# A hybrid decoder step on one core: NSA row maxima from paired 64-row products, a block pattern written on the chip, and one low part of the MLP weights made later

**Profile.** How to read it: one execution, slowest core, us unless ns; L and a number is a source line. 1 busy time by engine, 2 the same in 40 slices (tenths; PEclk the granted TensorE clock), 3 DMA queues, 4 the chain that set the end, 5 groups by cost and what they waited for, 6 DMA issues and landing times. The chain is left out here.

```text
span 3194.4 us, 55262 instructions
## 1 busy us (share of the span) xinstructions
PE 3082.8 (97%) x22268; PEld 2932.0 (92%) x22268; DVE 1820.7 (57%) x2685; ACT 1090.3 (34%) x1953; POOL 1622.7 (51%) x1044
## 2 busy tenths in 40 slices
PE   8999989899999999999999999999989999999998
PEld 8999968899999999998889788788869999999998
DVE  5973167626655586666201255665554755577676
ACT  5320155323433443342100234333331433343335
POOL 5444223545777777775412022111125577778775
PEclk9999999899999999999999999899999999999999
DMA  5122232231444564433241331200161344464441
GB/s 158 40 83 69 78 60 61 68 108 45 144 145 145 179 202 136 142 132 122 85 124 31 89 83 35 49 6 6 32 201 53 107 140 146 150 223 146 141 138 70
DMA packets 343281, 333.44 MB, mean 104 GB/s; under 512 B 72957, under 2 KB 261903, under 8 KB 342612
## 3 DMA queue, kind: packets, MB, share of 16 engines
q1 hardware_dynamic: 339308, 329.09, 33.2%
q10 hardware_dynamic: 3720, 0.83, 0.2%
HBM read 225.24 MB, written 95.83 MB: 101 GB/s over the span
## 5 line engine op out<-in xcount | busy, mean ns | idle before, releaser
L2408 PE MATMUL ps<-u_r,wslots_r 128*128 128x272 f32 x5400 | 700.1, 289 | 3.0 <-issue 2.5
L2408 PEld LDWEIGHTS ps<-u_r,wslots_r 128*128 128x128 f32 x5400 | 686.9, 189 | 4.1 <-issue 3.5
L2408 PE MATMUL ps<-hn_r,wslots_r 128*128 128x272 f32 x2856 | 516.4, 290 | 5.5 <-DVE early L2704 4.8
L2408 PE MATMUL ps<-low_r,wslots_r 128*128 128x272 f32 x2544 | 473.9, 288 | 1.9 <-issue 1.9
L2408 PEld LDWEIGHTS ps<-hn_r,wslots_r 128*128 128x128 f32 x2856 | 420.5, 190 | 6.1 <-issue 6.1
L2751 DVE TENSOR_TENSOR xT<-xT,ps 128x544 f32<-128x544 f32 x448 | 314.5, 715 | 174.4 <-PE ps L2408 174.0
L2408 PEld LDWEIGHTS ps<-low_r,wslots_r 128*128 128x128 f32 x2544 | 379.4, 189 | 2.0 <-issue 2.0
L2634 POOL TENSOR_TENSOR wslots_r<-rawm,wslots_r 128x512 fp32r<-128x512 f32 x154 | 237.8, 1548 | 82.2 <-ACT wslots_r L2521 81.9
L1874 PE MATMUL ps<-hn_r,wslots_r 128*128 128x364 f32 (+1 forms) x1360 | 266.0, 328 | 0.7 <-DVE Z L2077 0.7
L1874 PEld LDWEIGHTS ps<-hn_r,wslots_r 128*128 128x128 f32 x1360 | 229.4, 188 | 4.8 <-issue 1.8
L2634 POOL TENSOR_TENSOR wslots_r<-wslots,wslots_r 128x512 fp32r<-128x512 f32 x120 | 180.0, 1500 | 92.5 <-ACT wslots_r L2521 92.5
(11 more groups left out here) (780 smaller groups left out, 6176.4 us busy)
## 6 DMA issues: line engine op xcount, KB each, us to landing
hidden_rows<-early SPq DMA_DIRECT2D x160, 272.0 KB, 2.1
u<-hidden_rows SPq DMA_DIRECT2D x56, 544.0 KB, 4.2
low<-hidden_rows SPq DMA_DIRECT2D x32, 544.0 KB, 5.2
hidden_rows<-hn SPq DMA_DIRECT2D x64, 272.0 KB, 2.1
rawm<-in_w_down SPq DMA_DIRECT2D x64, 256.0 KB
raw<-in_w_in_even SPq DMA_DIRECT2D x28, 512.0 KB, 4.3
rawm<-in_w_up SPq DMA_DIRECT2D x56, 256.0 KB
hn<-hidden_rows SPq DMA_DIRECT2D x24, 544.0 KB, 4.2
```

The lines of the kernel that those rows point to most:

```text
L2408: m = pe.matmul(acc(i)[:, c], r32(w), r32(moved[:, qw * c:qw * (c + 1)]), start=start, stop=stop, skip_group_check=True)
```

**Starting point.**

| what | before |
|---|---|
| median time | 3190.34 us |
| profiled execution, its time and its span | 3196.28 us, 3194.4 us |
| PE busy | 3082.8 us (97%) |
| DVE busy | 1820.7 us (57%) |
| ACT busy | 1090.3 us (34%) |
| POOL busy | 1622.7 us (51%) |
| granted TensorE clock, mean | 0.981 |
| NSA, 2120 to 2160 us: PE, DVE, ACT busy | 39.71, 23.30, 13.98 us; clock 1.00 |
| NSA products of `maxima` for the selected and window branches (L4123) | 160 pieces, 58.2 us busy, 377 ns mean; 88 of them have 512 columns, 24 each 384, 256 and 128 |
| DVE reductions of these pieces (L4328) | 160, 88.3 us busy, 565 ns mean |
| mLSTM sample state, two loads of 512 KB, issued from 394.40 us | 7.1 us to landing |
| block pattern, one load of 256 KB, issued at 396.05 us | 9.7 us to landing |
| DVE `x_sum` in the first MLP (L2691, first 12) | 771 ns shortest, 772 ns median, 1885 ns longest |

**Task.**

```python
# layer 0, mLSTM: per sample sequence the state c (64 x 128 per head) enters the read-out
num = einsum('btsh,bshv->bthv', s, vc) + a_inter[..., None] * einsum('bthd,bhdv->bthv', qc, c)
# layer 1, NSA prompt: three softmax branches (compressed, selected, window), 8 query heads in 2 KV groups, head dim 64
def masked_softmax(logits, mask):
    lg = where(mask, logits, NEG_BIG)
    p = exp(lg - max(lg, axis=-1, keepdims=True)) * mask
    return p / maximum(sum(p, axis=-1, keepdims=True), 1e-30)
p_s = masked_softmax(einsum('bqgrd,bgqkd->bgrqk', q, ks) * scale + bias_s, (dist_s >= 0)[:, :, None])
p_w = masked_softmax(einsum('bqgrd,bkgd->bgrqk', q, kw) * scale + bias_w, mask_w)
# each layer's MLP
u = maximum(hn @ w_up[layer], 0)
x = x + (u * u) @ w_down[layer]
```

**Patch.**

- NSA, units 2 to 15, selected and window pieces: the low keys are left out of the product that gives the maximum. The contraction has 64 rows. Even pieces use the rows of the group, odd ones the other 64 rows, for which the high keys are copied there by four new DMAs (`KM`, in a free part of `Q`). Two pieces are issued one behind the other into the two banks, and then their bias products; both are dealt to the same step. The first two units, and the far and compressed pieces, stay as they were.
- mLSTM: the block pattern is written by two memsets of GpSimd in place of a DMA.
- MLP, both layers: GpSimd makes the low part of the first seven-product weight only after VectorE has made the last of its first 12 operand sums.

```diff
@@ mLSTM, sync
-            sp.dma_start(blocks, bass.AP(tensor=I["c_blocksample"].tensor, ...)).then_inc(s["blocks"], 16)
@@ mLSTM, gpsimd
+            step("no_block", E.memset(blocks, 0.0))
+            own_tokens = bass.AP(tensor=blocks.tensor, offset=blocks.offset, ap=[blocks.ap[0], [NS + NT, NB], [1, NT]])
+            step("blocks", E.memset(own_tokens, 1.0))
             need(dve_, ("qa", NC))
-            pool.wait_ge(s["blocks"], 16)
@@ MLP, gpsimd
             s1(1)
             s3(1)
+            need(dve_, ("x", "4", 3))
             low_of((1, "1"))
             s2(1)
             s4(1)
@@ NSA
+    KM = {"sel": Q[:, 4, 0:NPROMPT], "win": Q[:, 5, 0:NPROMPT]}
@@ which step a piece is dealt to
-            at_step[opens + x * width // len(mine[u])].append(m)
+            at_step[opens + x // 2 * 2 * width // len(mine[u])].append(m)
@@ NSA, sync
+            def copy_other_half(g):
+                for kind in ("sel", "win"):
+                    sp.wait_ge(act_.sem, act_.at(("k_high", kind, g)))
+                    sp.dma_start(plain(KM[kind][own[1 - g]]), plain(KA[kind][own[g], g, :])).then_inc(s[f"copy_m{g}"], 16)
             copy_keys(0)
+            copy_other_half(0)
...
             copy_keys(1)
+            copy_other_half(1)
@@ NSA, tensor
+            def maxima_of_both_halves(two_):
+                for m in two_:
+                    u, kind, r, a, b = tops[m]
+                    g, i = units[u]
+                    if m >= 2:
+                        need(dve_, ("top", m - 2))
+                    if m == mine[u][0]:
+                        pe.wait_ge(s[f"copy{u % 3}"], 16 * (u // 3 + 1))
+                        if u in (2, NC):
+                            pe.wait_ge(s[f"copy_m{g}"], 32)
+                    rows_, keys = (own[g], KA[kind][own[g], g, a:b]) if m % 2 == 0 else (own[1 - g], KM[kind][own[1 - g], a:b])
+                    mm = pe.matmul(top(m)[:, 0:b - a], r32(QA[rows_, u % 3, P * r:P * (r + 1)]), r32(keys), start=True, stop=b != P * (i + 1))
+                    if b != P * (i + 1):
+                        mm.then_inc(pe_.sem, pe_.mark(("top", m)))
+                for m in two_:
+                    u, kind, r, a, b = tops[m]
+                    g, i = units[u]
+                    if b == P * (i + 1):
+                        w = min(256, b - a)
+                        mm = pe.matmul(top(m)[:, b - a - w:b - a], r32(MK[:, 0, :]), r32(Br[:, 4 * g + r, 256 - w:256]), start=False, stop=True)
+                        mm.then_inc(pe_.sem, pe_.mark(("top", m)))
@@ the step loop
-                    for m in at_step[n]:
-                        maxima(m)
+                    halves = [m for m in at_step[n] if tops[m][1] in ("sel", "win")]
+                    for x in range(0, len(halves), 2):
+                        maxima_of_both_halves(halves[x:x + 2])
+                    for m in at_step[n]:
+                        if m not in halves:
+                            maxima(m)
```

More of the change, by code:

```diff
@@ L598, in spread @@
         return v.rearrange("p (h o) -> p h o", o=1).broadcast_to([v.shape[0], 4, n])
-    with pr.stage("mlstm", steps=["pe", "act", "dve", "pool"], sems=["masks", "later", "state", "blocks", "gam", "gate", "st"], inherited=[last_gate]) as (block, s):
+    with pr.stage("mlstm", steps=["pe", "act", "dve", "pool"], sems=["masks", "later", "state", "gam", "gate", "st"], inherited=[last_gate]) as (block, s):
         pe_, act_, dve_, pool_ = s["pe"], s["act"], s["dve"], s["pool"]
@@ L609, in _ @@
                     .then_inc(s["state"], 16)
-            sp.dma_start(blocks, bass.AP(tensor=I["c_blocksample"].tensor, offset=0, ap=[[0, P], [1, NB * NS]])).then_inc(s["blocks"], 16)
             sp.dma_start(gam[:, 0:4], I["mi_norm"][0].rearrange("(h v) -> v h", v=P), allow_slow_non_contiguous=True).then_inc(s["gam"], 16)
@@ L4022, in nsa_attention @@
     with pr.stage("nsa", steps=["pe", "act", "dve", "pool"],
-                  sems=["v", "far", "qs1", "qs2", "vc", "sample", "copy_k0", "copy_k1", "copy0", "copy1", "copy2", "row0", "row1", "row2"]) as (block, s):
+                  sems=["v", "far", "qs1", "qs2", "vc", "sample", "copy_k0", "copy_k1", "copy_m0", "copy_m1", "copy0", "copy1", "copy2", "row0", "row1", "row2"]) as (block, s):
         pe_, act_, dve_, pool_ = s["pe"], s["act"], s["dve"], s["pool"]
```

**Forecast.** The prediction took TensorE to set the pace in all three places. From 3190.3 us, minus 10 (NSA), 5.5 (mLSTM) and 4.5 (first MLP) gave 3170 us; it predicted 3171 us, range 3163 to 3181 us.

**Effect.** New time over old: 1.0025, so close to no change.

The changed kernel takes 3200.86 us (median of 17 runs, 3194.90 to 3206.53), the kernel before 3191.84 us (median of 17 runs, 3189.16 to 3199.62). The ratio is 1.0025, 95% interval 1.0018 to 1.0032: slower by 8 us (9.0 us between the medians), where faster was forecast.

The account below looks back on a forecast made before the run.

Parts of the forecast that it names:

- NSA, the step that failed: NSA steps: a pair of 64-row products costs about what one does; 12 us saved, a little lost, so minus 10 us.
- The little: NSA steps: switching between 64 and 128 rows, and VectorE getting two reductions at once, turn 12 us saved into 10 us.
- The way to the slower side: NSA steps: pairs don't overlap and each waits for both earlier reductions; about 3216 us; slower by over 0.2% 0.04.
- mLSTM, the right kind of wait: mLSTM stage: with memsets GpSimd's product runs from about 398; state loads near 402.5 become the last wait; minus 5.5 us.
- MLP, right in mechanism: First MLP: holding GpSimd back ends VectorE's sums about 4 us sooner; most gap and part slow clock go; minus 4.5 us.
- the second MLP: Second MLP: the low part already came after the sums, so nothing changes.

**Why the prediction was wrong.**

The forecast was 3171 us (3163 to 3181), from three terms: minus 10 us for NSA, minus 5.5 us for mLSTM, minus 4.5 us for the first MLP. Measured were 3200.86 us, against 3191.84 us before.

**NSA, the step that failed.** The forecast said that a pair of 64-row products costs about what one product does, so that 12 us go, with a little eaten by switching between 64 and 128 rows: minus 10 us. The first part held. The two products start within 0.01 us, and putting both on the same rows, which takes only the overlap away, lengthened the NSA steps by 11.3 us (303.6 to 314.9). The little was the error: what going from 128-row to 64-row weights and back costs was put at some 2 us for the stage (together with VectorE's two reductions at once) and measured 21.2 us (steps of 293.7 us with all 128 rows, 314.9 us with both products of each pair on the same 64 rows, same order and same columns).

That is about 0.4 us a pair, against 0.23 us saved where the shorter product has 512 columns and less where it is shorter. From the scores product to the values products such a pair takes 1.09 us with 64 rows, and 0.94 us with all 128 rows in the same order. Summed over all 72 pairs, from the instruction ahead of each to the first behind it, the two traces have 75.8 and 65.2 us: 10.5 us lost.

This is the main cause of the outcome: the borders cost 21.2 us, the overlap gives back 11.3 us, and the NSA steps end up 11.7 us longer. With NSA put back alone the kernel took 3188.19 us, ratio 0.9988, where the change has 1.0025; the steps went from 303.6 back to 291.9 us. With only the 128 rows put back, and dealing, order, waits and DMAs left as changed, it took 3189.97 us, ratio 0.9996, steps 293.7 us. With more borders (bias product behind every 64-row product) it took 3227.29 us, steps 334.7 us. So of the 11.7 us, 9.9 us are the row layout, overlap counted in, and 1.8 us the rest of the NSA edit. The Trainium skill, TensorEngine Tiling (Array Packing), Key Properties, states that "Mode switching requires drain", and that different tiles can load weights and multiply in parallel. The traces agree with both: a side-by-side start at 2120.90 and 2120.91, and a weight load that comes 0.32 us behind the start of the last matmul of the other layout.

The forecast took its evidence from eight 64-row products in a row in the mLSTM stage, 0.71 us against 1.05 us for 128 rows. That group shows the overlap, and nothing of the price of going in and out after every pair. The price could have been read in the kernel before, at a 48-row product of a compressed step that stands between 128-row layouts (timeline, PE):

```profile
2112.99 0.40 PE L4108 MATMUL ps<-more_r 68*48 68x512 f32 x1
2113.32 0.43 PE L4110 MATMUL ps<-BcT_r,more_r 48*48 48x512 f32 x1
2113.68 0.50 PE L4123 MATMUL ps<-more_r 128*128 128x512 f32 x1
2114.02 0.28 PE L4126 MATMUL ps<-early_r,more_r 128*128 128x256 f32 x1
```

It starts 0.33 us behind its forerunner and the next one 0.36 us behind it, and that one takes 0.34 us to its successor; elsewhere in the same stage a 512-column product takes 0.23 us to its successor (2120.78 to 2121.01 us).

**The way to the slower side.** The forecast named as its strongest way there pairs that don't overlap and waits for both reductions of the pair before, and gave 3216 us. The kernel did get slower, but not by this way. Neither happened: the overlap is there, and PE's waits for DVE's reductions in the steps were 2.6 us before (1.5 and 1.1) and 1.7 us after (1.1 and 0.6).

**mLSTM, the right kind of wait, but the wrong load.** The forecast was that the state loads become the last wait, near 402.5, and 5.5 us go. The last wait did become a state load, but the small one of the normalisers, issued from ScalarE's queue, which by the profile ended PE's wait at 405.57: the gap went from 6.06 to 2.94 us, 3.1 us. The forecast had looked at the two large loads only. The trace of the kernel before had the figure: the last of the four small loads was issued at 395.7 us and landed 9.4 us later, at 405.1, against 403.5 us for the second large one. It was hidden there because PE waited for GpSimd until 408.59.

**MLP, right in mechanism, then given back.** The forecast was that the sums end 4 us sooner, and that most of the 4.82 us gap and part of the half-speed stretch behind it go: 4.5 us. The sums took 8.43 us in place of 13.69, and the gap shrank by 3.4 us; the half-speed stretch behind it is gone. What it missed is that the held-back low part delays all of GpSimd's later ones: GpSimd ran 4.0 us ahead of the kernel before until it, and 0.6 us ahead or less for the next ten instructions, while PE was 7.8 us ahead. PE then waited five more times, 3.1 us together, 0.74 and 0.46 us of it for GpSimd itself, 0.33 and 0.31 us for ScalarE, 1.29 us for nothing that the profile names. The same five stand in the traces of all four further kernels that keep this edit (0.59 in place of 0.74 once); that the late low part is behind each of them isn't shown. Matching PE's products one to one between the two traces, the lead was 4.4 us ahead of the gap, 7.8 us behind it, 10.2 us behind the half-speed stretch, and back at 6.0 us some 30 us later, so about 1.6 us were left. For the second MLP nothing was forecast, and nothing happened: product by product the changed kernel is 3.8 us behind at its start and 4.1 us at its end.

**Sum.** Forecast for the last two together minus 10 us; measured with NSA put back 3.8 us by the ratio (1.0 to 6.7 us), which the 3.1 and 1.6 us read from the traces fit. The lead at the start of the NSA steps is larger, 6.8 us, but single executions here differ by several us. With NSA at plus 12 us in place of minus 10 us the kernel ends at plus 8 us.

**What to carry to other kernels.**

Row packing doesn't pay where one pair stands between 128-row products: here a pair had to save more than the 0.4 us that going in and out cost, and one pair of 512 columns saves 0.23 us. By these figures, as an estimate, two pairs of 512 columns in a row would just break even; no run here tried longer rows of them. Before packing, read how far ahead of its matmul the next weight load starts at such a border in a trace that has one. A gap that one load or one late low part ends has a next waiter close behind it; look for the slowest small load too, and for what the held-back engine must do afterwards.

**What the runs showed of the hardware.**

- A 68-row product behaves like one of 128 rows: its weights were loaded at 2120.35 under the matmul before, and it started at 2120.58. A 48-row one doesn't. In the changed kernel it started 0.33 us behind the scores product, and the 64-row product next in line started with it (timeline, PE):

```profile
2162.99 0.40 PE L4117 MATMUL ps<-more_r 68*64 68x512 f32 x1
2163.32 0.45 PE L4119 MATMUL ps<-BcT_r,more_r 48*64 48x512 f32 x1
2163.32 0.44 PE L4160 MATMUL ps<-more_r 64*128 64x384 f32 x1
2163.61 0.39 PE L4160 MATMUL ps<-Q_r,more_r 64*128 64x512 f32 x1
2163.93 0.39 PE L4168 MATMUL ps<-early_r,more_r 128*128 128x256 f32 x1
2164.15 1.05 PE L4190 MATMUL ps<-xT 128*128 128x128 f32 x8
```

- At such a place the 64-row pair wins, since both kernels have a border there (with 128 rows the next product starts 0.37 us behind the 48-row one, 2154.27 to 2154.64). With all 128 rows in the same order, the 48-row product to the values products took 1.02 us (2154.27 to 2155.29), in the changed kernel 0.83 us (2163.32 to 2164.15). Of the 72 pairs, six that stand right behind a 48-row product are faster with 64 rows, by 0.15 to 0.24 us; nearly all the others are slower:

```profile
2154.27 0.44 PE L4119 MATMUL ps<-BcT_r,more_r 48*64 48x512 f32 x1
2154.64 0.68 PE L4160 MATMUL ps<-more_r 128*128 128x384 f32 x2
2155.16 0.29 PE L4168 MATMUL ps<-early_r,more_r 128*128 128x256 f32 x1
2155.29 1.05 PE L4190 MATMUL ps<-xT 128*128 128x128 f32 x8
```

- PE counted as busy doesn't show such borders: the steps had 287.05 us of PE busy before and 298.24 us after, idle 5.05 and 5.56 us (spans of 292.10 and 303.80 us). Nor does the sum of the weight loads: PEld busy was 250.88 us before, 235.00 us in the change and 252.72 us (2007 to 2342 us) with the bias product behind every 64-row product, which has the most borders. What shows them is where a weight load starts: with its own matmul, and not under the one before.
- The trace with the bias product behind every 64-row product has two stretches of 20 us with a granted clock of 0.85 and 0.72, where the changed kernel had 1.00, though PE was shown busy all through (20.00 us of 20.00). It is one execution; that the borders caused it isn't shown.
